# Hybrid decoder layer: the key products of the decode attention shared and batched, VectorE's share of the key stage rewritten, the recurrence and the decode of the linear heads moved behind the softmax

## The edit

During the keys VectorE no longer runs the operations that read and write only SBUF in its fast modes (the negated maxima, the normalisation of the prompt's probabilities, the gates, two small products): they go to ScalarE, to GpSimd, behind the softmax, or are made unnecessary by working with negated logits. GpSimd multiplies four pages in one instruction; for the first three samples (12 chunks) it takes three pages and VectorE the fourth, with the query read from PSUM. Pages use six ring slots where they used eight. The last two projection blocks, the state and the output weights are loaded earlier and into other slots. The recurrence and then the one-step decode stand behind the softmax in the list, and the decode's gated outputs are finished last. The load of the expert biases and their split on GpSimd move from between softmax and values to behind the first head norm.

```diff
-BLOCK_SLOT = [0, 2, 4, 8, 10, 8, 10]
+BLOCK_SLOT = [0, 2, 4, 8, 10, 4, 8]
...
-PAGE_SLOTS = (6, 7, 0, 1, 2, 3, 4, 5)
+PAGE_SLOTS = (6, 7, 0, 1, 2, 3)
...
-        "pool_stage": ["const_a", "const_b", "const_c", "const_d", "bup_ok", "codes_ok"],
+        "pool_stage": ["const_a", "const_b", "const_c", "const_d", "new_rows", "bup_ok", "codes_ok"],
...
-        "act_stage": ["lb_exp", "ff_exp", "ff_ln", "snew_ok", "hf_sig", "st_o_ev", "lgT_ok", "gT_ok"],
-        "dve_stage": ["lb_in", "ff_na", "ff_w", "lf_one", "lfT_ok", "q_nat", "lf_nat", "lnew_ok", "c8_ok",
-                      "qk_new", "f_ok", "stz_zero", "tot_ok", "list_ok", "moe_done"],
+        "act_stage": ["lb_exp", "ff_exp", "ff_ln", "c8_ok", "snew_ok", "hf_sig", "f_ok", "knew_ok", "st_o_ev", "lgT_ok", "gT_ok"],
+        "dve_stage": ["lb_in", "ff_na", "ff_w", "lf_one", "lfT_ok", "q_nat", "lf_nat",
+                      "stz_zero", "tot_ok", "list_ok", "moe_done"],
...
-    w_out_sb = ring[:, 8:12, :].rearrange("p a (c n) -> p (a c) n", n=D)
+    w_out_half = tuple(ring[:, s:s + 2, :].rearrange("p a (c n) -> p (a c) n", n=D) for s in (8, 4))
...
-    work(0.9, "snew")
...
+    work(*HALVES.pop(0))
+    work(0.9, "snew")
...
-    work(1.2, "natural", 1)
...
-    HALVES = [(QUARTER / 2, "block", 6, m, k) for m in range(4) for k in range(2)]
-    for p, b in zip("aabababb", (0, 2, 0, 4, 2, 6, 4, 6)):
-        work(*HALVES.pop(0))
-        work(2.0 if p == "a" else 3.0, f"hgd_{p}", b)
+    PAGES, MUL = [], 5.2
+    T_KEYS = T_MM + 3.7 + 4 * QUARTER + 5.0
+    t = T_KEYS + 2.5
+    for j in range(NCHUNK):
+        t += 3.55 if j < 4 * SHARED else 4.65
+        PAGES.append((t, 0.0, "seq_k", j))
+        if j in (12, 14, 17, 21, 25):
+            PAGES.append((t + 0.5, 1.2, "natural", (j - 4) // 4 if j > 12 else 1))
+        if j == 26:
+            PAGES.append((t + 0.6, 0.0, "outs"))
+    T_SOFT = t + 0.5
+    T_V = T_SOFT + 14.0
+    for k, name in enumerate(("soft_max", "soft_diag", "soft_exp", "soft_sum", "soft_new")):
+        PAGES.append((T_SOFT + 2.5 * k, 0.5, name))
+    SOFT = [(0.0, ("hold", T_V - 4.0)), (0.0, ("silu_q",))]
+    for m in range(4):
+        work(QUARTER, "block", 6, m)
+    work(0.0, "w_out", 0)
+    work(0.0, "w_out", 1)
+    WORK += SOFT
...
-            if p == "d" and h == 0:
-                work(0.0, "w_out")
-    PAGES, MUL = [], 5.15
-    T_KEYS = T_MM + 3.7 + 4 * QUARTER + 5.0
+    for p, b in zip("aabababb", (0, 2, 0, 4, 2, 6, 4, 6)):
+        work(2.0 if p == "a" else 3.0, f"hgd_{p}", b)
+        if (p, b) == ("a", 2):
+            work(0.0, "hg_sq", HH - 1)
...
-        PAGES.append((T_KEYS + MUL * (j + 1) + 2.5 + (8.0 if j >= 4 else 0.0), 0.0, "seq_k", j))
-    T_KEYS += 8.0
-    for q in range(2, 6):
-        PAGES.append((T_KEYS + MUL * 4 * (q + 1) + 1.0, 1.2, "natural", q))
-    PAGES.append((T_KEYS + MUL * 24 + 10.0, 0.0, "outs"))
-    T_SOFT = T_KEYS + MUL * NCHUNK + 3.0
-    for k, name in enumerate(("soft_max", "soft_diag", "soft_exp", "soft_sum", "soft_new")):
-        PAGES.append((T_SOFT + 2.5 * k, 0.5, name))
-    for j in range(NCHUNK):
-        PAGES.append((T_SOFT + 14.0 + 2.5 * j, 1.2, "seq_v", j))
+        PAGES.append((T_V + 2.6 * j, 1.2, "seq_v", j))
...
-            PAGES.append((T_SOFT + 14.0 + 2.5 * j + 1.0, 0.0, "v_out", 0))
-    PAGES.append((T_SOFT + 14.0 + 2.5 * NCHUNK + 1.0, 0.0, "v_out", 1))
-    T_OUT = T_SOFT + 14.0 + 2.5 * NCHUNK + 2.0
+            PAGES.append((T_V + 2.6 * j + 1.0, 0.0, "v_out", 0))
+    PAGES.append((T_V + 2.6 * NCHUNK + 1.0, 0.0, "v_out", 1))
+    T_OUT = T_V + 2.6 * NCHUNK + 2.0
...
+        if step[0] == "hold":
+            now = max(now, step[1])
...
+        if step[0] == "hold":
+            continue
...
-    Q_BANKS = (2, 4)
+    Q_BANKS = (2, 4, 5, 6, 7, 6, 7, 6)
...
-            pages(cache_k, 0, c, CPG * c, (S("pt_mm"), 4 * ((PAGE_SLOTS[c]) // 2) + 4))
+            pages(cache_k, 0, c, CPG * c, (S("pt_mm"), 4 * (PAGE_SLOTS[c] // 2) + 4))
...
-        for c in range(NS):
-            pages(cache_v, 32, c, CPG * c, (S("k_used"), NCHUNK - NS + c + 1))
-        sp.wait_ge(S("k_used"), NCHUNK)
-        sp.wait_ge(S("z_ok"), 1)
-        for j in range(3):
-            load(b_up_rows[E * (j + 1):E * (j + 2), :], b_up[0], "bup_in")
+        for j in range(NCHUNK // NS * NS, NCHUNK):
+            pages(cache_k, 0, j % NS, CPG * j, (S("k_used"), j - NS + 1))
+        for j in range(NS):
+            pages(cache_v, 32, (NCHUNK + j) % NS, CPG * j, (S("k_used"), NCHUNK - NS + j + 1))
...
-                pages(cache_v, 32, c, t * (NS * CPG) + c * CPG, (S("v_used"), t * NS + c - NS + 1))
+                pages(cache_v, 32, (NCHUNK + c) % NS, t * (NS * CPG) + c * CPG, (S("v_used"), t * NS + c - NS + 1))
+        for j in range(NCHUNK // NS * NS, NCHUNK):
+            pages(cache_v, 32, (NCHUNK + j) % NS, CPG * j, (S("v_used"), j - NS + 1))
...
         def v_free(s):
-            sp.wait_ge(S("v_used"), NCHUNK - NS + PAGE_SLOTS.index(s) + 1)
+            last = max(j for j in range(NCHUNK) if PAGE_SLOTS[(NCHUNK + j) % NS] == s)
+            sp.wait_ge(S("v_used"), last + 1)
...
+        v_free(2)
...
-        for s in (4, 5):
-            v_free(s)
-            expert(0, 0, True, s)
...
+        sp.wait_ge(S("mix_ok"), 4)
+        for j in range(3):
+            load(b_up_rows[E * (j + 1):E * (j + 2), :], b_up[0], "bup_in")
+        sp.wait_ge(S("h_mm"), KC)
+        for s in (8, 9):
+            expert(0, 0, True, s)
+        sp.wait_ge(S("st_out"), 16)
+        for s in (10, 11):
+            expert(0, 0, True, s)
...
-        for s in range(8, RING):
+        for s in (4, 5):
...
+            if j == 8:
+                gp.wait_ge(S("pt_ev"), 8)
+                gp.tensor_tensor(qk_new, proj[:, FQ:FQ + 4, T:NT], proj[:, FK:FK + 4, T:NT], ALU.mult)
+                gp.wait_ge(S("dve_stage"), AT["lf_nat"])
+                g(gp.tensor_tensor(
+                    lf_new.rearrange("p h (b g) -> p h b g", b=B),
+                    ident[0:B, 0:B].unsqueeze(1).unsqueeze(3).broadcast_to([B, FH, B, NPG]),
+                    lf_rows[0:B, 2, :].unsqueeze(2).unsqueeze(3).broadcast_to([B, FH, B, NPG]), ALU.mult))
+                gp.nop().then_inc(S("pool_stage"), once("pool_stage", "new_rows"))
...
-            for g_ in range(CPG):
-                kv = ring[:, PAGE_SLOTS[c], 512 * g_:512 * g_ + 512]
-                last = gp.tensor_tensor(kv, kv, query(b), ALU.mult)
-            last.then_inc(S("k_mul"), 1)
+            n = CPG - 1 if b < SHARED else CPG
+            kv = ring[:, PAGE_SLOTS[c], 0:512 * n].rearrange("p (g n) -> p g n", g=n)
+            gp.tensor_tensor(kv, kv, query(b).unsqueeze(1).broadcast_to([P, n, FW]), ALU.mult).then_inc(S("k_mul"), 1)
...
         def lr(h):
...
+                pe.wait_ge(S("qb_ok"), B)
...
         def snew_mm():
-            pe.wait_ge(S("dve_stage"), AT["qk_new"])
-            pe.wait_ge(S("pool_stage"), AT["const_c"])
+            pe.wait_ge(S("pool_stage"), AT["new_rows"])
...
-            if b >= 2:
+            if b == 2:
+                pe.wait_ge(S("dve_stage"), AT["ff_na"])
+            if b >= 5:
...
-            mm(bank[Q_BANKS[b % 2]][:, :], negsel[:, b, :], q_rows, start=True, stop=True).then_inc(S("qb_mm"), 1)
+            mm(bank[Q_BANKS[b]][:, :], negsel[:, b, :], q_rows, start=True, stop=True).then_inc(S("qb_mm"), 1)
...
+                pe.wait_ge(S("k_used"), 4 * SHARED)
...
         def hg_b(h):
...
-                pe.wait_ge(S("vb_used"), B)
+                pe.wait_ge(S("nat_ev"), 9)
+                pe.wait_ge(S("fx_z"), FH)
+                pe.wait_ge(S("fx_pt"), FH)
...
         def hg_c(h):
...
-                pe.wait_ge(S("act_stage"), AT["st_o_ev"])
+                pe.wait_ge(S("fx_o_ev"), FC)
...
-                pe.wait_ge(S("w_out"), 16)
+                pe.wait_ge(S(f"w_out{k}"), 16)
...
-                last = mm(bank[OUT_BANKS[k][m_ % 2]][:, 0:NT], w_out_sb[:, 4 * (1 - k) + c, m_ * P:(m_ + 1) * P],
+                last = mm(bank[OUT_BANKS[k][m_ % 2]][:, 0:NT], w_out_half[k][:, c, m_ * P:(m_ + 1) * P],
...
-            if n in (3, 4) and m == 3:
-                act.dma_start(w_block(n + 2), w_in_c[:, :, 512 * ORDER[n + 2]:512 * ORDER[n + 2] + 512])\
-                   .then_inc(S(f"w_in{n + 2}"), 16)
-            if n == 5 and m == 3:
+            if n in (2, 3) and m == 3:
+                act.dma_start(w_block(n + 3), w_in_c[:, :, 512 * ORDER[n + 3]:512 * ORDER[n + 3] + 512])\
+                   .then_inc(S(f"w_in{n + 3}"), 16)
+            if n == 4 and m == 3:
...
+        def lf_nat():
+            act.wait_ge(S("pe_stage"), AT["lfn_mm"])
+            A(c_T, c_T, ACT.Copy, scale=1.0 / SCALE).then_inc(S("act_stage"), once("act_stage", "c8_ok"))
...
         def seq_q(b):
...
-            A(query(b), bank[Q_BANKS[b % 2]][:, :], ACT.Copy).then_inc(S("qb_ok"), 1)
+            A(query(b), bank[Q_BANKS[b]][:, :], ACT.Copy).then_inc(S("qb_ok"), 1)
...
```

(105 more changed lines are left out.)

## The computation

```python
proj = rmsnorm(h, g_mix) @ w_in                    # h: 264 x 1024, w_in: 1024 x 3592
hq, hf, hi, hg, fq, fk, fv, ff = split(proj)       # 7 blocks of 512 columns, and 8 forget logits

# linear heads (4 heads of 128 x 128 state)
q, f, k, v = silu(hq), lb + (1 - lb) * sigmoid(hf), 1 - f, hi
S_t = diag(f_t) S_{t-1} + k_t v_t^T ;  o_t = S_t^T q_t      # prompt: in chunks of 64; samples: one step
o_h = head_rmsnorm(o) * silu(hg)

# attention heads (8 heads of 64) with forget gates
prompt: softmax(q.k / 8 + c_t - c_s, causal) @ v             # c = cumsum(log_sigmoid(ff + bias))
sample: k_past, v_past = cache_k[page_table], cache_v[page_table]      # 8 x 2048 rows of 512: 33.6 MB each
        p = softmax([q.k_past / 8 + c_new + suffix, q.k_new / 8])
        o = p[:-1] @ v_past + p[-1] * v_new

h += concat(o_h, head_rmsnorm(o_f)) @ w_out
h += moe(rmsnorm(h))          # top 4 of 32 experts, SwiGLU; w_up 1024 x 2048 and w_down 1024 x 1024 of each
h += sigmoid(h @ w_ple_gate) * (p @ w_ple)
```

## Baseline

| what | value |
|---|---|
| median time of 3 runs (lowest to highest) | 1590.67 us (1587.57 to 1592.68) |
| time of the profiled execution, and its span | 1585.74 us, 1584.0 us |
| TensorE, VectorE, ScalarE, GpSimd busy | 1286.7, 472.6, 218.0, 192.1 us |
| mean granted TensorE clock | 0.918 of full speed |
| read from HBM | 511.54 MB |
| rate in most of the slices from 594 us on | 415 to 420 GB/s |
| TensorE busy in 80 to 120, 120 to 160, 160 to 200 us | 35.01, 3.28, 31.62 us |
| GpSimd busy in the same stretches | 29.88, 33.79, 29.21 us |

### Its profile

How to read it: one execution, slowest core, us unless ns; L and a number is a source line. 1 busy time by engine, 2 the same in 40 slices (tenths; PEclk the granted TensorE clock), 3 DMA queues, 4 the chain that set the end, 5 groups by cost and what they waited for, 6 DMA issues and landing times.

```text
span 1584.0 us, 17969 instructions
## 1 busy us (share of the span) xinstructions
PE 1286.7 (81%) x6461; PEld 609.7 (38%) x6461; DVE 472.6 (30%) x804; ACT 218.0 (14%) x426; POOL 192.1 (12%) x182
## 2 busy tenths in 40 slices
PE   6990868645678699998898898898898898898787
PEld 4660546421166343432332332332333333333346
DVE  3339555761255511201201201211111121021214
ACT  2210121021021210110110110110110110110111
POOL 4478655040000000000000000000000000000000
PEclk9995778856689789999999999999999999999899
DMA  9362554649944389999999999999999999999940
GB/s 325 115 243 83 206 186 160 207 123 387 392 154 159 149 342 416 417 418 417 418 418 418 417 419 418 416 419 419 415 419 418 416 418 419 416 418 418 416 186 28
DMA packets 130761, 516.63 MB, mean 326 GB/s; under 512 B 13649, under 2 KB 18562, under 8 KB 96834
## 3 DMA queue, kind: packets, MB, share of 16 engines
q1 hardware_dynamic: 120914, 501.65, 79.5%
q10 hardware_dynamic: 9664, 13.94, 2.6%
q0 software_dynamic: 144, 0.52, 0.1%
HBM read 511.54 MB, written 4.53 MB: 326 GB/s over the span
## 4 chain that ended last, share of the span: by engine, by line
PE 34%; DMA 25%; SPq 22%; DVE 11%; issue 3%; ACT 2%; POOL 1%; DVEq 0%; ACTq 0%
DMA ring<-in_w_up_dram 22%; SPq L504 10%; SPq L508 9%; PE bank L1091 6%; PE bank L1122 6%; PE bank L702 5%; PE bank L1066 3%; DVE small L1661 2%; SPq L473 2%; PE bank L1194 2%; DVE arena L1594 2%; PE bank L965 1%; DMA ring<-in_cache_v_dram 1%; DMA ring<-in_state_hgrn_dram 1%; POOL ring L635 1%
## 5 line engine op out<-in xcount | busy, mean ns | idle before, releaser
L1091 PE MATMUL bank<-ring,proj 128*64 128x512 f32 x2112 | 491.8, 600 | 77.8 <-DMA ring<-in_w_up_dram 76.3
L1091 PEld LDWEIGHTS bank<-ring,proj 128*64 128x64 f32 x2112 | 138.2, 136 | 424.8 <-DMA ring<-in_w_up_dram 220.4
L1928 DVE TENSOR_SCALAR arena<-bank 128x512 f32<-128x512 f32 x33 | 22.8, 691 | 777.2 <-PE bank L1100 777.2
L1122 PE MATMUL bank<-ring,arena 128*64 128x512 f32 x1056 | 237.4, 603 | 6.7 <-ACT arena L1437 6.7
L1122 PEld LDWEIGHTS bank<-ring,arena 128*64 128x64 f32 x1056 | 73.8, 139 | 148.4 <-issue 139.8
L635 POOL TENSOR_TENSOR ring<-ring,rows 128x512 f32<-128x512 f32 x96 | 117.9, 1266 | 66.9 <-DMA ring<-in_cache_k_dram 39.9
L702 PE MATMUL bank<-uT,ring 128*128 128x264 f32 x448 | 124.0, 428 | 0.8 <-issue 0.8
L702 PEld LDWEIGHTS bank<-uT,ring 128*128 128x128 f32 x448 | 90.3, 211 | 30.4 <-issue 13.2
L1433 ACT ACTIVATE arena<-arena 128x512 f32<-128x512 f32 x33 | 20.8, 630 | 562.7 <-DVE arena L1928 562.7
L1594 DVE TENSOR_REDUCE arena<-ring 128x32 f32<-128x2048 f32 x32 | 72.7, 2278 | 37.7 <-POOL ring L635 37.6
L1066 PE MATMUL bank<-arena,proj 128*128 128x128 bf16 x816 | 60.5, 229 | 11.7 <-DVE arena L1907 11.7
(11 more groups left out here) (347 smaller groups left out, 1024.3 us busy)
## 6 DMA issues: line engine op xcount, KB each, us to landing
ring<-in_w_up_dram SPq DMA_DIRECT2D x264, 1024.0 KB, 20.7
ring<-in_w_down_dram SPq DMA_DIRECT2D x132, 1024.0 KB, 23.7
ring<-in_cache_k_dram SPq DMA_DIRECT2D x128, 256.0 KB, 4.2
ring<-in_cache_v_dram SPq DMA_DIRECT2D x128, 256.0 KB, 8.2
ring<-in_w_in_dram SPq DMA_DIRECT2D x5, 2048.0 KB, 16.0
ring<-in_w_in_dram ACTq DMA_DIRECT2D x2, 2048.0 KB, 11.2
ring<-in_w_out_dram ACTq DMA_DIRECT2D x1, 4096.0 KB, 19.8
ring<-in_w_ple_gate_dram SPq DMA_DIRECT2D x2, 2048.0 KB, 10.5
```

What stands on the lines that cost most here:

```text
L1091: last = mm(bank[q][64 * hf:64 * hf + 64, :], x_slots[:, k, 64 * u:64 * u + 64], ring[:, k, q * 1024 + hf * 512:q * 1024 + hf * 512 + 512] ...
L1122: last = mm(bank[4][at:at + 64, :], hidden_T[:, (kk % 4) * P + (kk // 4) * 64:(kk % 4) * P + (kk // 4) * 64 + 64], ring[:, 8 + kk // 2, (k ...
```

## Forecast, written ahead of the run

Ahead of the experts' unchanged weight stream, one fixed order of steps lets one late engine hold all. Terms 33 + 8 + 10 + 10 + 10 - 5 - 4, about 62 us gained, gave 1528 us, range 1488 to 1565.

## Timing with the edit

The edit saved 2.9% of the run time.

The kernel went from 1589.12 to 1541.78 us (medians of four runs each), a ratio of 0.9705 with a 95% interval of 0.9674 to 0.9736: 47 us faster. The profiled execution took 1542.79 us, with a span of 1541.0 us. The expert weights stream at the same rate as before and the rest of the kernel has the same length, so the gain is made ahead of the first expert product.

What follows compares the result with a forecast made beforehand.

Steps and rivals of the forecast that it cites:

- the long wait: Keys: a VectorE operation on 128x2 elements took 35.4 us beside GpSimd's key products; removing it gives about 33 us back.
- twelve pages: Keys: twelve of GpSimd's 128 pages go to VectorE, 15 us, of which 8 us count since idle time remains.
- the decode that leaves the key stage: Keys: with the decode goes a wait of 11.5 us for the state; 10 us gained.
- GpSimd's split of the expert biases: First recurrence steps: the split no longer runs beside them, where a VectorE operation took 4.2 us; 10 us gained.
- the values become 5 us shorter: Values, 82 us before: output weights of 4 MB leave the stage, 10 us back; two fewer slots prefetched, 5 us lost.
- what stands between the values and the experts: After the values, 104 us before: the decode, now last, adds perhaps 10 us less what waits there already; 4 us lost.
- its way to the slower side: Recurrence and decode don't fit beside the values; output projection over 70 us later, 1600 us; chance of slower 0.06.

## Looking back

### Why the sum came out near while three of its terms were far off

The main cause of the gain, as far as runs show it, is that VectorE no longer waits for GpSimd during the keys. In the kernel before, one multiplication of 128x2 elements, on SBUF alone, took 35.42 us and ended 0.03 us after GpSimd's unbroken row of 44 key products; every other engine follows the same order of steps, and TensorE was busy 3.28 of 40 us around it. With one such operation per attention head put back into the changed kernel, one of the eight waited 15.97 us, again until GpSimd paused (159.70 and 159.68 us), and the kernel took 1562.6 in place of 1541.8 us. With only the attention's operations of that kind taken out of the kernel before, it took 1557.4 in place of 1583.2 us, although the four that make the forget gates then waited 21.19 us in their turn. So 21 to 26 us of the 47 are shown for the attention's operations. The change moved the gates to ScalarE as well and took the decode out of the key stage; no run did either alone, so what they brought is read from traces only.

The Trainium skill, in "SBUF — State Buffer", section "Who interferes with whom", says that a tensor_scalar can enter a mode that needs the port pair shared with GpSimd, that whoever comes second is blocked until the first has finished, and that a tensor_reduce never contends. The traces agree on the kinds: the key sums took 2.26 to 2.29 us throughout, beside GpSimd or not. On the length they agree in part. With the operations put back, seven of the eight were through in 0.17 to 2.44 us, less than one GpSimd product of 4.5 us. In the kernel before, during the split of the expert biases on GpSimd, VectorE products of 128x256 elements that take 0.42 us elsewhere took up to 4.28 us, and each ended 0.28 us after one GpSimd instruction. VectorE, then GpSimd:

```profile
338.80 4.28 DVE L1732 TENSOR_TENSOR arena<-arena 128x256 f32<-128x256 f32 x1
343.00 2.11 DVE L1733 TENSOR_TENSOR arena<-proj,arena 128x256 f32<-128x256 f32 x1
345.03 4.28 DVE L1734 TENSOR_TENSOR arena<-arena 128x256 f32<-128x256 f32 x1
```

```profile
338.68 4.12 POOL L646 TENSOR_TENSOR arena<-arena,masks 64x2048 f32<-64x2048 f32 x1
342.86 1.97 POOL L640 CAST masks<-arena 64x2048 bf16<-64x2048 f32 x1
344.91 4.12 POOL L648 TENSOR_TENSOR arena<-arena,masks 32x2048 f32<-32x2048 f32 x1
```

The long waits differ: GpSimd's instructions took 4.5 us beside the wait of 15.97 us, and 1.2 us beside the wait of 35.42 us. There the row had to end, not the instruction. What decides between the two is open.

Point by point:

- The prediction took 33 us for the long wait. The kernel before without the attention's waiting operations gives 31 us at the last key sum and 26 us at the end. Right.
- It took 8 us for twelve pages that VectorE multiplies in GpSimd's place. With the plan's distance between key chunks at 5.0 us with and without it, GpSimd's lighter load, the four-page instructions included, is worth 10.8 us at the last key sum; at the end it is 6 to 9 us, with intervals that overlap. Right in size. It is not what made the keys shorter: with GpSimd's load as before the last key sum was still 79 us earlier.
- It took 10 us for the decode that leaves the key stage. This term was too small, and another was missing. The keys ended 83 us earlier, where long wait, pages and decode added up to 51. Two runs in which GpSimd multiplies all 128 pages one by one show where more lay: the kernel before without the attention's waits, and the changed kernel with GpSimd's work as before and the plan's distance at 5.0 us. From GpSimd's last product to the last key sum it is 36.7 us in the first, with a wait of 10.09 us for the state and the decode's steps between the key sums, and 11.4 us in the second, where the decode has left: 25 us. And GpSimd's last product itself ends 23 us earlier (247.2 and 224.0 us), about the gates' wait of 21 us, which was not in the sum at all. The two kernels differ in their order too, so this split is read, not shown.
- It took 10 us for GpSimd's split of the expert biases, which no longer runs beside the first recurrence steps. The softmax stage became 12.2 us shorter. Right: beside the split, four products of the recurrence took 12.5 us where they take 1.7 elsewhere, and the product ahead of the first value product waited 7.83 us for the last of them. About 4 us come back, as the split now meets another head's operations at 381 us (3.52 and 1.93 us, where 0.68 and 0.43 are usual).
- It forecast that the values become 5 us shorter: the output weights out of the stream, two slots fewer. They became 6.4 us longer. The step that failed is the order: the last projection block stood between the first value chunks and held back the stream. With the plan's distance set to 5.0 us the block stood ahead of them and the values took 79.9 us, 3.2 less than before.
- It forecast that what stands between the values and the experts grows by 4 us: 10 us for the decode on its new place, less what waited there already, for which it named no row. This is the step that failed most: the stage right behind the values, with the first half of the output projection, the recurrence and the decode, grew by 47 us, from 44.4 to 91.5. Left out, the decode gave back 27 us; with recurrence and decode packed denser in the list, two heads moved beside the values and 18 us of that stage came back, 16 us of the whole. The prediction had the mechanism, as its way to the slower side, at 70 us and more, but not its likely size.

The decode pays in two ways on its new place. It runs alone, with no other work of TensorE between its products, and TensorE runs it at half clock. The products that spread v over the partitions, in the kernel before and then after (duration ns: least, median, most):

```profile
L886 PE MATMUL bank<-hi_rows,masks x16: 587/588/1217, 273.0 to 305.4; 8*128 8x512 f32 x16
```

```profile
L917 PE MATMUL bank<-hi_rows,masks x16: 1056/1056/1214, 402.8 to 423.4; 8*128 8x512 f32 x16
```

Before, they stood among the dense products of the projection, at a mean granted clock of 0.84 in the decode's stretch (284.7 to 310.2 us); after, the granted clock is 0.50, the lower of the two levels, 1.2 GHz, through the whole decode. What TensorE did ahead of it was the head norm, the output projection and the last head, with waits on VectorE of 1.6 to 7.6 us between them.

So by the two traces the change won 95 us up to the first value product and gave back 53 behind it. The predicted 1528 us lay only 14 us below the measured 1541.8 because two errors nearly cancelled, and that is luck: the forecast had 34 us too little for keys and softmax (61 forecast, 95 measured), and 54 us too much for the values and what stands behind them (a gain of 1 forecast, a loss of 53 measured). The plan that orders the list holds 27.5 us that the change left lying: one planned distance, changed from 3.55 and 4.65 to 5.0 us, brought 1514.2 us with the same instructions.

### What to carry to other kernels

Where GpSimd works through a queue without a gap, look at VectorE's timeline for tiny operations with durations of many microseconds, and compare their ends with the ends of GpSimd's rows. Here one operation of 128x2 elements waited 35 us, and taking its kind out of the attention brought 26 us, more than GpSimd's lighter load. When it was taken away, the gates waited 21 us in its place, so look at all operations of the kind that meet the row, not at the longest alone. And when work is moved out of a full stage, check that the stage it goes to has room in the fixed order as well as on the engine: the same decode cost 27 us where it stood alone, and two heads of the recurrence 18 us of their stage that the values could have hidden.

### What the runs showed of the hardware

- A VectorE operation that has to wait for GpSimd can be passed over by GpSimd's next instructions for as long as they follow without a pause: by about 29 of 1.2 us in the kernel before (35.42 us), and by three of 4.5 us with the operation put back (15.97 us). It does not always happen: seven of the eight operations put back were through in 0.17 to 2.44 us. In both kernels GpSimd's row ended when it had to wait for key pages; since VectorE frees the slots, the pages ahead, eight slots or six, bound such a wait.
- Beside the split of the expert biases in the kernel before, VectorE products of 128x256 elements waited for one GpSimd instruction each: 4.28 us beside one of 4.12 us, where 0.42 us is usual.
- One GpSimd instruction over four pages saves little: 4.51 us in place of four that follow each other in 4.91 us (16 in 19.64 us).
- In the decode behind the softmax TensorE was busy for 29.46 of 30.60 us, with products of 8 rows and of single columns, and the granted clock stood at 0.50 throughout; a product of 8 rows took 1056 ns, where it took 588 ns among the projection's products.
